# A projection that keeps four weight tiles and prepares the next stage's first weights

**Profiler page.** How to read it: one execution, slowest core, us unless ns; L and a number is a source line. 1 busy time by engine, 2 the same in 40 slices (tenths; PEclk the granted TensorE clock), 3 DMA queues, 4 the chain that set the end, 5 groups by cost and what they waited for, 6 DMA issues and landing times. The chain is left out here.

```text
span 2981.7 us, 45894 instructions
## 1 busy us (share of the span) xinstructions
PE 2811.2 (94%) x17561; PEld 2525.6 (85%) x17561; DVE 1503.7 (50%) x2636; ACT 897.2 (30%) x1796; POOL 440.1 (15%) x688
## 2 busy tenths in 40 slices
PE   7989999988999999999989999998989999999996
PEld 3556667768999999999979688676979999999995
DVE  1023476545644443453572888654565435445356
ACT  1112444221421120211231678764052112012122
POOL 0000000001111111111110144661011111111110
PEclk8988989979999999999988999999999999999998
DMA  8450000010111111111112156002011111111111
GB/s 333 145 168 1 22 8 1 1 43 29 50 40 45 50 44 48 50 36 57 35 59 76 36 177 188 14 8 93 23 57 42 43 50 46 46 50 34 58 34 70
DMA packets 53508, 179.59 MB, mean 60 GB/s; under 512 B 7272, under 2 KB 16040, under 8 KB 48328
## 3 DMA queue, kind: packets, MB, share of 16 engines
q1 hardware_dynamic: 51008, 173.85, 17.7%
q10 hardware_dynamic: 2344, 3.61, 0.6%
HBM read 163.31 MB, written 13.51 MB: 59 GB/s over the span
## 5 line engine op out<-in xcount | busy, mean ns | idle before, releaser
L836 PE MATMUL ps<-t_hh,t_wh 128*128 128x352 f32 x2112 | 683.9, 324 | 18.2 <-DVE t_wlo L961 11.5
L836 PE MATMUL ps<-t_hl,t_wh 128*128 128x352 f32 x2112 | 678.6, 321 | 0.0
L836 PE MATMUL ps<-t_hh,t_wlo 128*128 128x352 f32 x2112 | 678.3, 321 | 0.0
L961 DVE TENSOR_TENSOR t_wlo<-t_wraw,t_wh 128x1024 fp32r<-128x1024 f32 (+2 forms) x152 | 164.8, 1085 | 734.5 <-POOL t_wh L811 734.5
L836 PEld LDWEIGHTS ps<-t_hh,t_wh 128*128 128x128 f32 x2112 | 397.6, 188 | 22.9 <-DVE t_wlo L961 13.5
L836 PEld LDWEIGHTS ps<-t_hl,t_wh 128*128 128x128 f32 x2112 | 398.2, 189 | 0.0
L836 PEld LDWEIGHTS ps<-t_hh,t_wlo 128*128 128x128 f32 x2112 | 397.3, 188 | 0.0
L935 ACT ACTIVATE t_u<-ps 128x320 f32<-128x320 f32 (+1 forms) x352 | 123.1, 390 | 909.1 <-PE ps L836 851.2
L836 PE MATMUL ps<-t_sh,t_wh 128*128 128x352 f32 x1056 | 342.2, 324 | 2.2 <-DVE t_xT L1034 1.7
L836 PE MATMUL ps<-t_sl,t_wh 128*128 128x352 f32 x1056 | 340.8, 323 | 0.0
L836 PE MATMUL ps<-t_sh,t_wlo 128*128 128x352 f32 x1056 | 340.8, 323 | 0.0
(11 more groups left out here) (383 smaller groups left out, 4594.4 us busy)
## 6 DMA issues: line engine op xcount, KB each, us to landing
t_wraw<-in_wfi SPq DMA_DIRECT2D x88, 512.0 KB, 3.8
t_wada<-in_wada SPq DMA_DIRECT2D x32, 1024.0 KB, 6.6
t_bdsa<-in_wada SPq DMA_DIRECT2D x32, 512.0 KB, 5.8
t_wraw<-in_wfo SPq DMA_DIRECT2D x32, 384.0 KB, 3.1
t_wraw<-in_wfo SPq DMA_DIRECT2D x32, 320.0 KB, 2.9
t_bdsa<-in_wo SPq DMA_DIRECT2D x15, 512.0 KB, 7.9
t_xT<-in_xT SPq DMA_DIRECT2D x1, 4224.0 KB, 20.1
x_scratch<-t_xT SPq DMA_DIRECT2D x1, 4224.0 KB, 14.0
```

What stands on the lines that cost most here:

```text
L836: mm = nc.tensor.matmul(ps[:, bank, 0:NT], w[:, b, k], x[:, slots[k], cols], start=k == n == 0, stop=k == total - 1 and n == 2)
L961: nc.vector.tensor_tensor(wlo[:, b, 0:k], raw[:, b, 0:k], wh[:, b, 0:k].bitcast(F32), ALU.subtract) \
```

**Old kernel.**

| | before |
|---|---|
| median of 3 runs (lowest, highest) | 2987.62 us (2984.81, 2989.12) |
| the profiled execution's own time | 2983.47 us |
| its span | 2981.7 us |
| mean granted TensorE clock | 0.957 |
| PE busy | 2811.2 us (94%) |
| DVE busy | 1503.7 us (50%) |
| ACT busy | 897.2 us (30%) |
| POOL busy | 440.1 us (15%) |

**Computes.**

```python
D_MODEL = 1024; D_FF = 2816; DN_ALPHA = 4.0 ** 0.25
for l in range(2):
    ...
    out = o @ W['w_out_even'][i]        # layer 0; layer 1: o @ W['w_out_odd'][j]; both 1024 x 1024
    x = layer_norm(DN_ALPHA * x + g_m * out, W['ln_mix_g'][l], W['ln_mix_b'][l])
    h = x * (1 + sc_f) + sh_f
    u = h @ W['ffn_w_in'][l]            # 1024 x 5632
    ...                                 # conv, SiLU gate, down-projection, second layer_norm
```

**Modification.** The projection gets four slots for split weights instead of two (the raw tile keeps two), and its loops are written out. The first four output tiles are taken tile by tile on six banks as before; the last four are taken third by third on three banks. A new class `Ring` holds the feed-forward's two first weight tiles, at the top of the memory; their load, cast and subtraction are issued inside the projection's block and no longer in `ffn_stage`. In the projection's closing part, the sum of squares and the reciprocal of the second third, and the hand-out of that reciprocal to all partitions, come into the block too. The second layer norm of each layer keeps its closing part of two tiles.

```diff
+class Ring:
+    SLOTS = 2
+    def __init__(self, m, layer, norm):
...
+            self.raw = m.sb(f"wraw{layer}", [P, self.SLOTS, KT, P], c)
+            self.wh = m.sb(f"wh{layer}", [P, self.SLOTS, KT, P], c, F32R)
+            self.wlo = m.sb(f"wlo{layer}", [P, self.SLOTS, KT, P], c, F32R)
...
+    def sync(self, sp):
+        for b in range(self.SLOTS):
+            sp.dma_start(self.raw[:, b], self.sources[b]).then_inc(self.loaded[b], 16)
+    def gpsimd(self, pool, nc):
+        for b in range(self.SLOTS):
+            pool.wait_ge(self.loaded[b], 16)
+            nc.gpsimd.tensor_copy(self.wh[:, b], self.raw[:, b]).then_inc(self.w_hi, 1)
+    def low(self, dve, nc, b):
+        dve.wait_ge(self.w_hi, b + 1)
+        nc.vector.tensor_tensor(self.wlo[:, b], self.raw[:, b], self.wh[:, b].bitcast(F32), ALU.subtract) \
+            .then_inc(self.w_lo, 1)
 def down_stage(m, tag, wd, rhs, layer, part, ctx, norm, restore=False):
+    SLOTS = 4
-    wh = m.sb("wdh" + tag, [P, 2, KT, P], ctx, F32R)
-    wlo = m.sb("wdl" + tag, [P, 2, KT, P], ctx, F32R)
+    wh = m.sb("wdh" + tag, [P, SLOTS, KT, P], ctx, F32R)
+    wlo = m.sb("wdl" + tag, [P, SLOTS, KT, P], ctx, F32R)
...
+    FIRST = NTOK * (KT - SLOTS)
+    norm.begin(rhs, SLOTS)
+    def place(j, t):
+        if j < KT - SLOTS:
+            q = NTOK * j + t
+            return q, q % BANKS
+        q = FIRST + SLOTS * t + j - (KT - SLOTS)
+        return q, q % NTOK
...
+            ring.sync(sp)
...
             norm.gpsimd(pool)
+            ring.gpsimd(pool, nc)
...
+            def unit(j, t):
+                q, bank = place(j, t)
+                if t == 0:
+                    pe.wait_ge(S["w_lo"], j + 1)
+                if q >= FIRST + NTOK:
+                    pe.wait_ge(S["added"], q - NTOK + 1)
+                elif q >= BANKS:
+                    pe.wait_ge(S["added"], q - BANKS + 1)
...
     def early_tensor(self, pe, product, tally, tallied, done):
+        m, last = self.m, self.closing - 1
+        for u in range(last + 1):
+            product(u, 0)
         product(0, 1)
+        mean(m, pe, tally, 0, tallied, done, self.closing)
+        for u in range(1, last):
+            product(u, 1)
+        if self.long:
+            self.total(pe, 0)
+        product(last, 1)
         product(0, 2)
+        if self.long:
+            self.hand_out(pe, 0)
+        mean(m, pe, tally, 1, tallied, done, self.closing)
+        if not self.long:
+            self.total(pe, 0)
+        for u in range(1, last):
+            product(u, 2)
+        if self.long:
+            self.total(pe, 1)
+        product(last, 2)
+        if self.long:
+            mean(m, pe, tally, 2, tallied, done, self.closing)
+            self.hand_out(pe, 1)
...
+    def early_long(self, dve, drained, done):
+        last = self.closing - 1
+        for u in range(last + 1):
+            drained(u, 0)
+        drained(0, 1)
+        self.centre(dve, 0, done)
+        for u in range(1, last):
+            drained(u, 1)
+        self.ring.low(dve, self.m.nc, 0)
+        drained(last, 1)
+        self.invert(dve, 0)
+        drained(0, 2)
+        self.normed(dve, 0)
+        self.centre(dve, 1, done)
+        for u in range(1, last):
+            drained(u, 2)
+        self.invert(dve, 1)
+        drained(last, 2)
+        self.ring.low(dve, self.m.nc, 1)
+        dve.wait_ge(done, NTOK)
+        dve.wait_ge(self.S["spread"], 2)
...
     def scalar(self, act):
-        self.root(act, 1)
+        if not self.long:
+            self.root(act, 1)
     def vector(self, dve, between=None):
         modulate(0, 0)
-        self.invert(dve, 1)
+        if not self.long:
+            self.invert(dve, 1)
...
-        between(0)
-        between(1)
+        if between:
+            between(0)
+            between(1)
 def ffn_stage(m, layer, hh, hl, ring, ctx, norm, result):
-            norm.sync(sp)
-            norm.high(pool)
-            norm.hand_out(pe, 1)
-            norm.vector(dve, lambda b: split_lo("up", 1, b, b))
+            norm.vector(dve)
```

More of the change, by code:

```diff
@@ L167, in toeplitz @@
     return out
+class Ring:
+    SLOTS = 2
+    def __init__(self, m, layer, norm):
+        size = self.SLOTS * KT * P * 4
+        with ExitStack() as c:
+            self.room = 3 * size
+            m.sb(f"below_ring{layer}", [P, (m.nc.sbuf_bytes_remaining - self.room) // 4], c)
+            self.raw = m.sb(f"wraw{layer}", [P, self.SLOTS, KT, P], c)
+            self.wh = m.sb(f"wh{layer}", [P, self.SLOTS, KT, P], c, F32R)
+            self.wlo = m.sb(f"wlo{layer}", [P, self.SLOTS, KT, P], c, F32R)
+        self.sources = [m.d["wfi"][layer, 0, :, b] for b in range(self.SLOTS)]
+        for n in ("w_in0", "w_in1", "w_hi", "w_lo"):
+            norm.S[n] = m.sem(f"ring{layer}_{n}")
+        self.loaded = [norm.S["w_in0"], norm.S["w_in1"]]
+        self.w_hi, self.w_lo = norm.S["w_hi"], norm.S["w_lo"]
+    def sync(self, sp):
[9 more added lines that the diff above has]
+            .then_inc(self.w_lo, 1)
 def down_stage(m, tag, wd, rhs, layer, part, ctx, norm, restore=False):
     nc, ps = m.nc, m.ps
+    SLOTS = 4
     raw = m.sb("wdraw" + tag, [P, 2, KT, P], ctx)
-    wh = m.sb("wdh" + tag, [P, 2, KT, P], ctx, F32R)
-    wlo = m.sb("wdl" + tag, [P, 2, KT, P], ctx, F32R)
+    wh = m.sb("wdh" + tag, [P, SLOTS, KT, P], ctx, F32R)
+    wlo = m.sb("wdl" + tag, [P, SLOTS, KT, P], ctx, F32R)
     xh = m.sb("dh" + tag, [P, KT, N], ctx, F32R)
@@ L183, in down_stage @@
     loaded = [m.sem(f"wd{tag}_loaded{u}") for u in range(2)]
-    names = ("w_hi", "w_lo", "x_hi", "x_lo", "ready", "added", "scaled", "turns", "restored", "tallied",
-             "mean")
+    names = ("w_hi", "w_lo", "x_hi", "x_lo", "ready", "added", "scaled", "restored", "tallied", "mean")
     S = {n: m.sem(f"down{tag}_{n}") for n in names}
@@ L188, in down_stage @@
     BANKS = 2 * NTOK
-    ROUNDS = KT // 2
-    LAST = ROUNDS - 1
     pieces = [(0, slice(0, HALF)), (0, slice(HALF, KT))] + [(t, slice(0, KT)) for t in range(1, NTOK)]
-    norm.begin(rhs)
+    FIRST = NTOK * (KT - SLOTS)
+    norm.begin(rhs, SLOTS)
+    ring = norm.ring
+    def place(j, t):
[4 more added lines that the diff above has]
+        return q, q % NTOK
     with nc.Block() as block:
@@ L195, in _ @@
         def _(sp):
[L196 to L204, removed]
+            for j in range(KT):
+                if j >= 2:
+                    sp.wait_ge(S["w_lo"], j - 1)
+                sp.dma_start(raw[:, j % 2], wd[j]).then_inc(loaded[j % 2], 16)
+                if j == 1 and restore:
+                    sp.dma_start(m.xT[:], m.xsave).then_inc(S["restored"], 16)
+            ring.sync(sp)
         @block.gpsimd
         def _(pool):
[L208 to L219, removed]
+            for j in range(KT):
+                pool.wait_ge(loaded[j % 2], 16 * (j // 2) + 16)
+                if j >= SLOTS:
+                    pool.wait_ge(S["ready"], NTOK * (j - SLOTS + 1))
+                nc.gpsimd.tensor_copy(wh[:, j % SLOTS], raw[:, j % 2]).then_inc(S["w_hi"], 1)
             norm.gpsimd(pool)
+            ring.gpsimd(pool, nc)
         @block.scalar
@@ L239, in _ @@
         def _(pe):
[L240 to L243, removed]
+            def unit(j, t):
[6 more added lines that the diff above has]
+                    pe.wait_ge(S["added"], q - BANKS + 1)
+                n = 0
                 for k in range(KT):
-                    if first and u == 0 and (k == 0 or t == 0 and k == HALF):
+                    if j == 0 and (k == 0 or t == 0 and k == HALF):
                         pe.wait_ge(S["x_lo"], t + 2 if t else k // HALF + 1)
                     for w, x in ((wh, xh), (wh, xl), (wlo, xh)):
-                        mm = nc.tensor.matmul(ps[:, bank, 0:NT], w[:, u, k], x[:, k, t * NT:(t + 1) * NT],
+                        mm = nc.tensor.matmul(ps[:, bank, 0:NT], w[:, j % SLOTS, k], x[:, k, t * NT:(t + 1) * NT],
                                               start=n == 0, stop=n == 3 * KT - 1)
@@ L251, in unit @@
                 mm.then_inc(S["ready"], 1)
[L253 to L265, removed]
@@ L266, in _ @@
-            norm.early_tensor(pe, last, tally, S["tallied"], S["mean"])
+            for j in range(KT - SLOTS):
+                for t in range(NTOK):
+                    unit(j, t)
+            norm.early_tensor(pe, lambda u, t: unit(KT - SLOTS + u, t), tally, S["tallied"], S["mean"])
         @block.vector
         def _(dve):
-            def low(i, u):
-                dve.wait_ge(S["w_hi"], i * 2 + (u + 1))
-                nc.vector.tensor_tensor(wlo[:, u], raw[:, u], wh[:, u].bitcast(F32), ALU.subtract).then_inc(S["w_lo"], 1)
@@ L275, in drain, with low, unit @@
-            def drain(i, u, t, at):
-                bank = u * NTOK + t
-                dve.wait_ge(S["ready"], i * BANKS + (at + 1))
+            def low(j):
+                dve.wait_ge(S["w_hi"], j + 1)
```

(98 more changed lines are left out.)

**Estimate beforehand.** TensorE was taken as the limit nearly everywhere, starved by VectorE between projection and feed-forward; 4.35 us shed less 1.1 us net cost gave about 3.3 us per layer, 6.6 us in two: 2981 us, range 2975 to 2987.

**After the run.** Change in run time: +0.63%.

| | before | after |
|---|---|---|
| median (lowest, highest), 5 runs each | 2986.39 us (2983.71, 2989.12) | 3005.05 us (2999.18, 3010.26) |
| ratio to before, 95% interval | | 1.0063 [1.0049, 1.0076] |
| the profiled execution's own time | 2983.47 us | 3010.26 us |
| its span | 2981.7 us | 3008.5 us |
| mean granted TensorE clock | 0.957 | 0.956 |

The kernel became slower by 18.7 us, 0.63%. The profiled execution of after was the slowest of its five.

A forecast was written before the change was run, and what follows sets the result against it.

The forecast's parts named there:

- the sum's last one: Whole kernel: 4.35 us shed less net cost 1.1 us wins about 3.3 us per layer, 6.6 us in two, giving 2981 us.
- The forecast's way to a slower kernel: Projection: drains behind three banks or unrolled code stall TensorE 5 us per layer, giving 2991 us; chance of slower 0.08.
- 2.5 us paid before the projection's products end: Ahead of the boundary: sum of squares 1.42 us, switching about 0.5, hand-out about 0.65; products end about 2.5 us later.
- 1.4 us won in the tail behind them: After the projection's last product: a hand-out replaces a sum, so the block closes about 1.4 us sooner.
- the splits and the modulation behind the block boundary: VectorE's chain after the boundary: two weight splits leave, 2.35 us; modulation falls from 3.01 to 1.58 us, saving 1.43.
- a wait of VectorE that goes away: Before the reciprocal of the last third: VectorE's 0.57 us wait goes, since TensorE reaches that sum earlier.

**Why the prediction was wrong.**

The prediction was 2981 us, 6.6 us faster; the kernel took 3005.05 us, 18.7 us slower (ratio 1.0063, interval 1.0049 to 1.0076).

**The main cause is where the change puts the feed-forward's weights, not what it does in the projection.** An unused buffer below them, a filler, moves the weight buffers to the top of the memory, so that the input of the feed-forward's matmuls starts 96 bytes past the weights modulo 128, instead of 0. There 631 up-products (the matmuls with `ffn_w_in`) in 100 us become 620 (158.5 to 161.3 ns from one to the next) and 313 down-products (those of the down-projection) in 50 us become 310, without one idle moment of TensorE in these windows: 22.7 us over two layers. Two runs show it from both sides. The changed kernel with the weights 32 bytes lower took 2982.11 us (ratio 0.9989, interval 0.9976 to 1.0001), 22 us less. The kernel before with 32 bytes of padding below its weights, and nothing of the change, took 3002.13 us (1.0055, interval 1.0033 to 1.0077). A third tells distance from place: with the change's weights left where they are and the input moved by 32 bytes as well, the kernel took 2980.35 us (0.9979, interval 0.9964 to 0.9994). Nor do other engines' accesses to the memory cause it: in those gaps from one up-product to the next in which VectorE, ScalarE and GpSimd ran nothing and no DMA moved data, the mean was 159.0 ns before and 162.1 ns after (some 1700 gaps of each trace).

**The step that failed** is the sum's last one: "So about 3.3 us is won in each layer, 6.6 us in two: 2981 us". It put at nothing, without giving a reason, any change in the products behind TensorE's last wait; by the counts they took 22.7 us longer. It counted what the change orders and left out what it allocates, though the text on the change said that the weights go to the top of the memory. The forecast's way to a slower kernel, drains that fall behind three banks, did not occur: within the changed projection's products in layer 0 TensorE's only wait, 8.7 us at their start, is for the split input, and was 9.1 us before; none is for a drain.

**The terms at the change's own place were nearly right.** The forecast, for each layer, was 2.5 us paid before the projection's products end, 1.4 us won in the tail behind them, 3.8 us won by the splits and the modulation behind the block boundary, and 0.6 us by a wait of VectorE that goes away. After less before, from the products' start (in layer 0 at 633.7 before and 644.1 after); the lengths in brackets are those of layer 0, before and after:

| stretch | forecast | layer 0 | layer 1 |
|---|---|---|---|
| start of the products to VectorE's last tally (97.85, 99.5 us) | +2.5 | +1.7 | +2.3 |
| last tally to VectorE's first work behind the boundary (5.07, 3.93 us) | -1.4 | -1.1 | -1.0 |
| from there to the split of the second third (19.73, 15.81 us): weight splits and slow modulation | -3.8 | -3.9 | -3.9 |
| from there to TensorE's last wait (15.90, 16.67 us) | -0.6 | +0.8 | 0.0 |
| sum | -3.3 | -2.6 | -2.6 |

The last stretch misses the forecast in both layers. In layer 1 the wait had not been there: in the kernel before, VectorE goes from the split at 2184.34 straight to the reciprocal at 2185.98. In layer 0 the wait of 0.57 us is gone, but two things took more than it gave. The multiplication behind the reciprocal now began while GpSimd's cast still ran (to 766.21; before, the cast had ended at 759.20, ahead of the multiplication at 759.27) and took 0.95 us instead of 0.53. And VectorE stood 0.91 us for TensorE's hand-out. The lines of after (start us, duration us, engine, line, operation; in brackets the idle time before and what ended it):

```profile
765.04 0.43 PE L907 MATMUL ps<-t_hh,t_wh 128*128 128x352 f32 x1 [1.82 <-DVE t_hl L663]
...
767.51 1.38 PE L441 MATMUL ps<-t_rs,t_ones 128*128 128x352 f32 x2
...
769.02 3.15 DVE L558 TENSOR_TENSOR t_xT<-t_xT,ps 128x1408 f32<-128x1408 f32 x2 [0.91 <-PE ps L441]
```

At this point the granted clock was at its lower level, after TensorE had stood still for 6.14 and 1.82 us in the 21 us before it fell; at the same point of the kernel before it was 1.00, and the hand-out's row took 0.75 us instead of 1.38. The windows of after (busy us and count for PE, PEld, DVE, ACT and POOL, then granted clock, DMA share, GB/s):

```profile
766.40:768.10 1.70, 1.70 (x8) 1.45 (x6) 1.70 (x2) 0.00 (x0) 1.70 (x2) 0.54 0.00 0
768.10:769.90 1.80, 1.80 (x7) 1.51 (x6) 0.89 (x2) 0.00 (x0) 0.06 (x1) 0.50 0.00 0
```

Layer 1 of the changed kernel has the same order of instructions, and TensorE stands still there for 6.55 and 1.57 us, but the clock stays at 1.00 and VectorE does not wait for the hand-out. So the lower clock made that wait; why it came in one layer alone is open. The lines of layer 1, after:

```profile
2201.49 0.43 PE L907 MATMUL ps<-t_hh,t_wh 128*128 128x352 f32 x1 [1.57 <-DVE t_hl L663]
...
2203.53 0.75 PE L441 MATMUL ps<-t_rs,t_ones 128*128 128x352 f32 x2
...
2204.49 3.14 DVE L558 TENSOR_TENSOR t_xT<-t_xT,ps 128x1408 f32<-128x1408 f32 x2
```

Two layers at 2.6 us make 5.2 us. The changed kernel with its weights 32 bytes lower, and with its input moved by 32 bytes instead, came out 3.3 and 6.3 us under the kernel before (0.9989 and 0.9979 of about 2985 us), the first with an interval that reaches no change. So most of the forecast gain of 6.6 us was there, and the matmuls took four times as much back: 22.7 less 5.2 makes 17.5 of the 18.7 us measured.

The Trainium skill's page "SBUF — State Buffer", in "A bandwidth-pool intuition that's wrong (but worth ruling out)", gives TensorE a second, independent read port for loading weights. In the runs here the two reads do not behave as independent in time: with everything else the same, the distance between the streamed input and the weights moved the time from one matmul to the next by up to 2.8 ns. The Trainium skill's page "SBUF — State Buffer", in "Operand start alignment", asks only for a multiple of the element's size, and says that its rule is about legality and not speed; here 32 bytes, a multiple of that, cost 0.55%.

Which part of the chip the two reads share was not tried and stays open; the runs show only the dependence on distance.

**What to carry to other kernels.**

When a change moves a buffer, compare the count of matmuls in equal stretches in which TensorE is fully busy, before and after: a busy share of 100% says nothing of their rate. For matmuls like these, keep weights and streamed input at the same offset modulo 128 where the allocation leaves a choice, and look at a filler or a new buffer in a diff as a change to every operand above it. Before a wait is counted as a gain in every layer, look for it in each, and ask what the work behind it will then run beside: here a wait of 0.57 us stood in one layer alone, and without it the next operation ran beside GpSimd's cast and took 0.42 us longer.

**What the runs showed of the hardware that was not expected.**

The time from one matmul to the next (float32 split in parts, 128x128 weights, 352 columns, granted clock 1.00) depends on the distance of the two operands in a partition. From the counts in windows without an idle moment, in ns:

| start of the input past the weights, modulo 128 bytes | up-products (3 x 8 in a sum) | down-products (3 x 5 or 3 x 6 in a sum) |
|---|---|---|
| 0 (kernel before) | 158.5 | 159.7 |
| 32 | 159.5 | 159.2 |
| 64 | 159.7 | 160.3 |
| 96 (the change) | 161.3 | 161.3 |

One window holds some 630 or 310 matmuls, so a count of one is 0.25 ns in the first column and 0.5 ns in the second. The means over all matmuls of a kind in a trace (gaps of 200 ns and more left out), in the order of the rows, are 159.1, 160.1, 160.2 and 162.1 ns for the up-products and 160.9, 160.2, 160.6 and 162.2 ns for the down-products. Only 96 slows both kinds; for the down-products the other three distances lie within 0.7 ns, and 0 is not the fastest of them.

That the pattern repeats every 128 bytes rests on two pairs of the up-products: input and high weights are 75776 bytes apart in the kernel before and 155008 in the two kernels at distance 0, all with 631 in 100 us, and 75808 and 155040 apart in the two kernels at 96, with 619 and 620. The distance modulo 128 is not all that counts: among the up-products, which all have the same, the mean time to the next start rose from 160.8 to 164.5 ns for high input by high weight, from 158.0 to 162.0 for high input by low weight, and only from 158.6 to 159.7 for low input by high weight. Why these differ is open.
